# Sharing weight blocks between two token tiles in a two-layer decoder trunk with expert retrieval

## The chip, the cores and the metric

The kernel runs on one core of a Trainium2 chip, in float32. The metric is device time in microseconds; the median of three runs of the kernel before is 3270.77 us (3270.62 to 3274.19).

## The reference

A trunk of two layers over 512 tokens of width 1024. Each layer has a token mixer and a channel mixer, each behind an RMS norm; a last norm closes it.

The mixer projects h with `w_in` into queries, keys and values of three attentions: six heads with forget gates (a cumulative sum of log-sigmoid gates goes into the logits), four latent heads (low-rank queries and keys, rotary part) and six stick-breaking heads. All are causal. Their outputs are normed per group and projected by `w_out`.

The channel mixer retrieves experts: `q = h @ w_query` gives 8 heads x 2 halves of 128, which are scored against 128 keys each; the top 16 of each half, then the top 16 of the 256 sums, name 16 of 16384 experts a head, 128 a token. Then

```
act = einsum('cd,chkd->chk', xi, u[ids])
a = gelu(act) * g                       # g: softmax of the 16 best scores
out = einsum('chk,chkd->cd', a, v[ids])
```

Each token reads 128 rows of 4 KB of u and 128 of v.

## The kernel before, in words

The tokens are four tiles of 128 (P). A step n is one tile in one layer, STEPS = 8; tile n+4 is tile n in layer 1, so its input norm needs the experts of step n added. Every engine has its own program, a straight list in the order that the Python code writes it; all meet only at semaphores.

**Weights.** `w_in`, `w_out` and `w_query` are cut into 16 blocks of up to 384 columns (BLOCKS: fq, fk, fv, cc, sq, sk, sv, wo0 to wo2, wq0 to wq5). SP loads them into a ring of two slots (w_ring), block i+2 when TensorE is done with block i. All 16 are loaded again in each of the 8 steps. `cols_T` uses a block as the stationary side (result transposed, 128 tokens as columns of a product); `rows_of` uses hT as the stationary side and the block's columns as the moving side.

**Step.** `mixer(n)` projects and prepares latent heads and gates; `attention(n)` goes head by head (scores on TensorE, masked in `first` by VectorE, exp on ScalarE, stick-breaking heads with a scan in `second`, transposes and PV on TensorE); `output(n)` norms y and multiplies by wo; `routing(n, g)` does the top-16 work on VectorE for half g (4 of the 8 heads), with `best16` and a one-hot lookup. After half 0 VectorE norms the input of step n+1 (`norm_in`), so that TensorE does fq, fk and fv of step n+1 beside half 1.

**Experts.** POOL gathers with indirect DMAs (L474 for u, L488 for v), each one row of 4 KB for each of 128 tokens: 512 KB. They go into a ring of 16 rows (four groups of four). For u, `dot_rows` on VectorE multiplies each row with the normed h, kept in PSUM in acc (`open_acc`, L1276), into dots (L1288). When 128 dots are there, gelu (ScalarE) and the gates (L1272, VectorE) give coefficients, which are transposed and spread; for v, `sum_rows` on TensorE (L720) sums the rows into acc, which now is the accumulator. `add_experts` (L1293) adds acc to x. So of each tile a u phase and a v phase follow each other, and never overlap, as acc is one.

**Places.** The order of this work among the step's is written down: PLACE_NAMES are points in a step (cc, ..., head1 to head15, y, z, wo, ffn, g0a to g0f, g1a to g1d, last) which all engines pass in the same order, and PHASES[m] says from which place to which the dots of step m (u) and its sums (v) are spread evenly, in groups of four rows, and where acc is added. Before, for m > 0, dots stand from (m+1, cc) to (m+1, head3), sums from (m+1, head7) to (m+1, last), addition at (m+1, last); the dots of step 0 begin at (0, g1b). Step 7 has no step after it: its two phases are the tail.

PSUM tiles are rings as well: pa (two banks, projections and scores), pb (two banks, transposes), yp (attention output and key scores). A `fill` waits until the engine named in the list has emptied the tile before.

Of the kernel before, what the change touches and what calls it, by code (L numbers as in the profile page):

```python
# [19 lines left out]
U32 = mybir.dt.uint32  # L20
# [4 lines left out]
P = 128  # L25
# [46 lines left out]
def BLOCKS_SEEN(n):  # L72
# [4 lines left out]

R = 16
# [14 lines left out]
PLACE_NAMES = (["cc", "sq", "sk", "sv", "cum", "kvup"] + [f"head{i}" for i in HEAD_POINTS] + ["y", "z", "wo", "ffn"]  # L93
               + ["g0" + x for x in "abcdef"] + ["g1" + x for x in "abcd"] + ["last"])
PLACES = [(n, x) for n in range(STEPS) for x in PLACE_NAMES]
# [42 lines left out]
class Places:  # L138
# [5 lines left out]
    def next(self, n, label):  # L144
        assert PLACES[self.i] == (n, label), (PLACES[self.i], n, label)
        self.i += 1
        return n, label

# [29 lines left out]
IN = [("fq", "a"), ("fk", "a"), ("fv", "a")]  # L178

def pa_fills():
    out = [(0, x, e) for x, e in IN]
    for n in range(STEPS):
        out += [(n, x, e) for x, e in [("cc", "v"), ("kf", "v"), ("sq", "a"), ("cum", "v"), ("sk", "a"), ("sv", "a"),
                                       ("qup", "v"), ("kvup", "a")]]
        out += [(n, f"s{i}", "v") for i in range(HEADS)]
        out += [(n, f"wo{i}", "v") for i in range(3)]
        out += [(n, f"wq{i}", "a") for i in range(6)]
        out += [(n + 1, x, e) for x, e in IN if n + 1 < STEPS]
    return out  # L190

def pb_fills():
    out = [(0, "hT0", "v"), (0, "hT1", "v")]
    for n in range(STEPS):
        def at(*labels):
            out.extend((TURN_AT[n, x], "coT", "a") for x in labels if (n, x) in TURN_AT)
        at("cc", "sq")
        out.append((n, "ncT", "v"))
        at("sk")  # L200
        out.append((n, "cqT", "v"))
        at("sv", "cum")
        out += [(n, x, "a") for x in ("qTm", "kTm")]
        at("kvup")
        for i in range(HEADS):
            out.append((n, f"p{i}", "a"))
            if i < FH + MH:
                at(f"head{i}")
        at("y")
        out += [(n, x, "v") for x in ("yT0", "yT1")]  # L210
        at("z", "wo")
        out += [(n, x, "a") for x in ("gT0", "gT1")]
        at("ffn", *["g0" + x for x in "abcdef"])
        out += [(n + 1, x, "v") for x in ("hT0", "hT1") if n + 1 < STEPS]
        at(*["g1" + x for x in "abcd"], "last")
    return out + [(m, "coT", "a") for m in TAIL]

# [3 lines left out]
PY = Ring(1, [(n, x, e) for n in range(STEPS) for x, e in (("y", "v"), ("ks0", "a"), ("ks1", "a"), ("ct", "v"))])  # L221
# [3 lines left out]
def numbered(rows):  # L225
# [4 lines left out]
NORM_NO = numbered([(0, "in")] + [(n, k) for n in range(STEPS) for k in ("lat", "y", "ffn")])  # L230
H_NO = numbered([(0, "in")] + [(n + (k == "in"), k) for n in range(STEPS) for k in ("lat", "y", "ffn", "in")
                               if k != "in" or n + 1 < STEPS])
ROUTE_NO = numbered([(n, g) for n in range(STEPS) for g in range(2)])
# [5 lines left out]
def trunk(nc, x_d, w_blocks, w_in_kf, fgate_b, attn_gT, lat_gT, out_gT, ffn_g, final_g, w_uq, w_ukv, keys_T, u_d, v_d, consts_d, out_d):  # L239
    with ExitStack() as ctx:  # L240
# [9 lines left out]
        hT = sb("hT", [P, KC, P])  # L250
# [6 lines left out]
        qT = sb("qT", [P, 10, P])  # L257
        picked = sb("picked", [P, 3, P])
# [135 lines left out]
        def _(sp):  # L394
# [4 lines left out]
            def other_loads():  # L399
                for t in range(1, TILES):  # L400
                    load(x_all[:, t, :], x_d[0, t * P:(t + 1) * P, :])
# [1004 lines left out]
```

## Time and profile before

| | us |
|---|---|
| median of runs | 3270.77 |
| profiled execution | 3282.37 |
| its span | 3280.6 |
| TensorE busy | 1811.4 (55%) |
| VectorE busy | 2009.0 (61%) |
| ScalarE busy | 344.3 (10%) |
| GpSimd busy | 1951.7 (59%) |
| mean granted TensorE clock | 0.738 of 2.4 GHz |

The span is the time from the first to the last instruction; the profiled execution is one run of the program, with 1.8 us around its span. Busy time is what instructions of an engine took. GpSimd's is the issuing of the gathers.

### The profile page before, as it was taken

All of it is one profiled execution on the core that took longest, in us unless ns stands there. A gap on an engine that the chain in (4) does not pass through costs nothing.

```text
span 3280.6 us, 30492 instructions
## 1 busy us (share of the span) xinstructions
PE 1811.4 (55%) x10528; PEld 1063.5 (32%) x10528; DVE 2009.0 (61%) x4869; ACT 344.3 (10%) x883; POOL 1951.7 (59%) x2064
## 2 busy tenths in 40 slices
PE   7734578426773388721586337843678427760044
PEld 5623235303442145421263213521335204430011
DVE  1398725886177952689236882478726796189800
ACT  1200110002100031000210011000210003100000
POOL 1046665666656765567745666556665666667765
PEclk9766589756897578865798558976589756875578
DMA  6389999999999999999999999999999999999998
GB/s 225 116 336 388 409 397 414 412 410 388 393 413 412 409 383 387 412 412 410 409 389 413 411 410 402 388 413 411 385 392 414 412 410 366 395 410 410 410 410 348
DMA packets 318071, 1273.83 MB, mean 388 GB/s; under 512 B 35808, under 2 KB 37600, under 8 KB 301536
## 3 DMA queue, kind: packets, MB, share of 16 engines
q0 software_dynamic: 294912, 1073.87, 82.4%
q1 hardware_dynamic: 23008, 198.03, 14.9%
q8 instruction: 85, 1.39, 0.2%
q14 instruction: 66, 0.54, 0.0%
HBM read 1269.66 MB, written 2.10 MB: 388 GB/s over the span
## 4 chain that ended last, share of the span: by engine, by line
DMA 34%; PE 24%; POOL 19%; DVE 14%; issue 8%; ACT 1%; POOLq 0%; DVEq 0%; ACTq 0%
DMA ring<-in_u_dram,ids 18%; DMA ring<-in_v_dram,ids_T 12%; POOL ring L474 9%; DVE ring L1288 9%; POOL ring L488 9%; PE pa L523 8%; PE acc L720 7%; DMA w_ring<-in_w_blocks_dram 4%; PE pa L534 4%; PE pb L510 2%; PE pa L605 1%; PE yp L626 1%; ACT scr L775 1%; PE pa L552 0%; DVE scr L1190 0%
## 5 line engine op out<-in xcount | busy, mean ns | idle before, releaser
L488 POOL DMA_INDIRECT ring<-in_v_dram,ids_T x1024 | 975.7, 953 | 649.9 <-PE acc L720 354.6
L474 POOL DMA_INDIRECT ring<-in_u_dram,ids x1024 | 965.1, 943 | 656.0 <-issue 279.4
L1288 DVE CUSTOM_DVE_ANT_0 ring<-ring,acc 128x1024 f32<-128x1024 f32 x1024 | 1211.8, 1218 | 78.3 <-DMA ring<-in_u_dram,ids 55.8
L720 PE MATMUL acc<-ring,spread 128*32 128x512 f32 x4096 | 602.5, 721 | 294.2 <-DMA ring<-in_v_dram,ids_T 294.1
L523 PE MATMUL pa<-hT,w_ring 128*128 128x128 f32 x3584 | 442.8, 287 | 32.6 <-DVE scr L1048 13.2
L523 PEld LDWEIGHTS pa<-hT,w_ring 128*128 128x128 f32 x3584 | 429.6, 201 | 71.4 <-issue 44.3
L720 PEld LDWEIGHTS acc<-ring,spread 128*32 128x32 f32 x4096 | 134.8, 123 | 641.7 <-issue 634.3
L534 PE MATMUL pa<-w_ring,hT 128*128 128x384 f32 (+1 forms) x768 | 265.2, 506 | 36.1 <-DMA w_ring<-in_w_blocks_dram 35.3
L510 PE MATMUL pb<-consts,scr 128*128 128x128 f32 (+1 forms) x600 | 139.0, 367 | 217.6 <-DVEq L1097 128.7
L601 PE MATMUL pa<-kT_fox,qT 64*128 64x128 f32 (+3 forms) x96 | 67.6, 805 | 289.6 <-DVE nmax L1113 282.9
L510 PEld LDWEIGHTS pb<-consts,scr 128*128 128x128 f32 (+1 forms) x600 | 91.8, 181 | 353.6 <-DVEq L1097 138.3
L534 PEld LDWEIGHTS pa<-w_ring,hT 128*128 128x128 f32 x768 | 157.4, 210 | 144.5 <-DMA w_ring<-in_w_blocks_dram 46.7
L1199 DVE MAX8 top<-scr 128x8 f32<-128x128 f32 x256 | 52.6, 278 | 214.0 <-ACTq L915 213.4
L1293 DVE TENSOR_TENSOR x_all<-x_all,acc 128x1024 f32<-128x1024 f32 x8 | 9.8, 1221 | 213.5 <-PE acc L720 213.5
L601 PEld LDWEIGHTS pa<-kT_fox,qT 64*128 64x128 f32 x96 | 23.3, 301 | 311.5 <-DVE nmax L1113 291.4
L1183 DVE TENSOR_TENSOR x_all<-x_all,pa 128x384 f32<-128x384 f32 (+1 forms) x24 | 12.2, 510 | 160.4 <-PE pa L534 160.4
L510 PE MATMUL pb<-consts,gel 128*128 128x128 f32 x8 | 3.4, 429 | 165.8 <-DVE gel L1272 165.8
L848 ACT ACTIVATE scr<-scr,nmax 128x128 f32<-128x128 f32 (+3 forms) x80 | 44.8, 560 | 460.0 <-DVE nmax L1113 459.9
L1120 DVE SCALAR_TENSOR_TENSOR scr<-scr 128x128 f32<-128x128 f32 (+3 forms) x48 | 23.8, 497 | 110.1 <-PE pb L510 107.0
L866 ACT COPY scr<-pb 128x128 f32<-128x128 f32 (+3 forms) x128 | 53.9, 421 | 319.0 <-PE pb L510 318.8
L1288 DVE DVE_READ_ACCUMULATOR2_ANT dots<- 128x1 f32 x1024 | 83.8, 82 | 0.0
L605 PE MATMUL pa<-kT_mla,qT 96*128 96x128 f32 (+3 forms) x64 | 42.7, 769 | 66.5 <-DVE nmax L1113 66.5
(142 smaller groups left out, 1598.7 us busy)
## 6 DMA issues: line engine op xcount, KB each, us to landing
w_ring<-in_w_blocks_dram SPq DMA_DIRECT2D x104, 1536.0 KB, 9.3
w_ring<-in_w_blocks_dram SPq DMA_DIRECT2D x24, 1024.0 KB, 8.5
ring<-in_u_dram,ids POOLq DMA_INDIRECT x1024, 14.7
ring<-in_v_dram,ids_T POOLq DMA_INDIRECT x1024, 12.9
x_all<-in_x_dram SPq DMA_DIRECT2D x4, 512.0 KB, 12.6
out_dram<-x_all SPq DMA_DIRECT2D x4, 512.0 KB, 7.7
w_kf<-in_w_in_kf_dram SPq DMA_DIRECT2D x8, 152.0 KB, 11.6
ffn_gain<-in_ffn_g_dram SPq DMA_DIRECT2D x2, 512.0 KB, 11.3
```

What stands on the lines that cost most here:

```text
L474: pool.indirect_dma_start(out=ring[:, u_slot(i, j), :], out_offset=None, in_=u_d, in_offset=bass.IndirectOffsetOnAxis(ap=ids[:, m % 2, i * ...
L488: pool.indirect_dma_start(out=ring[:, v_slot(i, j), :], out_offset=None, in_=v_d, in_offset=bass.IndirectOffsetOnAxis(ap=ids_T[:, m % 2, i ...
L510: mm = nc.tensor.transpose(pb[0:rows, PB.slot(n, label), i * P:(i + 1) * P], s, ident)
L523: mm = nc.tensor.matmul(pa[:, PA.slot(n, label), j * P:(j + 1) * P], block_of(i)[:, c, j * P:(j + 1) * P], hT[:, c, :], start=(c == 0), st ...
L534: mm = nc.tensor.matmul(pa[:, PA.slot(n, label), 0:w], hT[:, c, :], block_of(i)[:, c, :], start=(c == 0), stop=(c == KC - 1))
L601: nc.tensor.matmul(o, qT_fox[r, i // 2, :], kT_fox[r, i // 2, 0:w], start=True, stop=False)
L605: mm = nc.tensor.matmul(o, qT_mla[:, i - FH, :], kT_mla[:, i - FH, 0:w], start=True, stop=True)
L720: mm = nc.tensor.matmul(acc[j * QUAD:(j + 1) * QUAD, c * 512:c * 512 + 512], spread[:, q % 2, j, first:first + QUAD], ring[:, v_slot(i, j) ...
L848: nc.scalar.activation(p, s, ACT.Exp, scale=-1.0, bias=nmax[:, i:i + 1], accum_out=rsum[:, i:i + 1]).then_inc(s_p, 1)
L866: nc.scalar.copy(pt[:, i % 2, 0:w], pb[:, PB.slot(n, f"p{i}"), 0:w]).then_inc(pb_free["a"], 1)
L1199: ins = nc.vector.max(v[:, a:b], s)
L1288: nc.vector.tensor_tensor_reduce(row, row, acc[:], 1.0, 0.0, ALU.mult, ALU.add, dots[:, i * G + j:i * G + j + 1]).then_inc(s_dot, 1)
```

## The change

Steps are grouped by PLAN: steps 0 and 1 alone, then (2, 3), (4, 5) and (6, 7) together. A stage loads the 16 weight blocks once, so they are loaded 5 times. `cols_T` multiplies a block with 128 or 256 columns of hT (which holds two tiles); its results go to PSUM in parts of one bank. `rows_of` and all other work is done for one tile after the other within the stage. Attention of both tiles follows each other, then wo for both, then routing half 0 of both and half 1 of both. The input norm for the next stage now stands after all routing of this one. Buffers hT, qT, stat, best, gsum, ids_f and lat hold two tiles; `picked` goes into the second tile's queries.

The places get a tile number, and PHASES is a table of its own for each step. Steps 6 and 7 have no entry: they are the tail (TAIL).

```diff
+PLAN = [(0,), (1,), (2, 3), (4, 5), (6, 7)]
+def places_of(ts):
+    return (["norm", "fk", "fv", "cc", "sq", "sk", "sv"]
+            + [f"{x}{t}" for t in range(len(ts)) for x in ("cum", "kvup")]
+            + [x for t in range(len(ts)) for x in [f"head{i}.{t}" for i in HEAD_POINTS] + [f"y{t}", f"z{t}"]]
+            + ["wo", "ffn"]
+            + [f"g{g}{x}{t}" for g in range(2) for t in range(len(ts)) for x in "abcd"] + ["last"])
...
-PHASES = {m: ((m + 1, "cc") if m else (0, "g1b"), (m + 1, "head3"), (m + 1, "head3"), (m + 1, "head7"), (m + 1, "last"))
-          for m in range(STEPS - 1)}
+PHASES = {
+    0: ((1, "norm"), (1, "head3.0"), (1, "head3.0"), (1, "head7.0"), (2, "fv")),
+    1: ((2, "cc"), (2, "head5.1"), (2, "head5.1"), (2, "head9.1"), (2, "g1a1")),
+    2: ((2, "g1c1"), (3, "sv"), (3, "sv"), (3, "kvup0"), (3, "head1.1")),
+    3: ((3, "head3.1"), (3, "ffn"), (3, "ffn"), (3, "g0b0"), (3, "last")),
+    4: ((4, "norm"), (4, "sv"), (4, "sv"), (4, "kvup0"), (4, "head1.1")),
+    5: ((4, "head3.1"), (4, "ffn"), (4, "ffn"), (4, "g0b0"), (4, "last")),
+}
...
+def last_fill(ts, label):
+    if label in ("fq", "fk", "sq", "sk") or label.startswith("wq"):
+        i = int(label[2:]) + 10 if label.startswith("wq") else BLOCK_FILLS.index(label)
+        return ts[0], f"{label}.{len(parts_of(ts, i)) - 1}"
+    return ts[-1], label
...
                     if i >= WSLOTS:
-                        sp.wait_ge(pa_full, PA.full(n, BLOCK_FILLS[i - WSLOTS]))
+                        sp.wait_ge(pa_full, PA.full(*last_fill(ts, BLOCK_FILLS[i - WSLOTS])))
...
-            def cols_T(n, i, label):
+            def cols_T(ts, i, label):
+                T = len(ts)
+                weights(ts[0], i)
+                for k, cs in enumerate(parts_of(ts, i)):
+                    lab = f"{label}.{k}"
+                    fill(ts[0], PA, "pa", pa_free, lab)
+                    for j in cs:
+                        o = (j - cs[0]) * T * P
+                        for c in range(KC):
+                            mm = nc.tensor.matmul(pa[:, PA.slot(ts[0], lab), o:o + T * P],
+                                                  block_of(i)[:, c, j * P:(j + 1) * P],
+                                                  hT[:, c, 0:T, :].rearrange("p t n -> p (t n)"),
+                                                  start=(c == 0), stop=(c == KC - 1))
+                    mm.then_inc(pa_full, 1)
```

On TensorE, mixer and routing of a stage read (mixer shortened to its order):

```diff
+            def mixer(ts):
+                for n in ts: ...                       # transposes of the normed input, hT
...
+                cols_T(ts, 0, "fq")
+                rows("norm")
+                cols_T(ts, 1, "fk")
+                rows("fk")
+                for n in ts:
+                    rows_of(n, 2, "fv")
+                rows("fv")
...
+                for j in range(3):
+                    for n in ts:
+                        pe.wait_ge(pb_free["v"], PB.done(n, "yT1"))
+                        rows_of(n, 7 + j, f"wo{j}")
+                rows("wo")
...
+                query(2)
+                for t in range(len(ts)):
+                    key_scores(t, 0)
+                query(3)
+                rows("g0c0")
+                query(4)
+                rows("g0d0")
+                query(5)
+                if len(ts) == 2:
+                    for x in "abcd":
+                        rows(f"g0{x}1")
+                rows("g1a0")
+                key_scores(0, 1)
+                for x in "bcd":
+                    rows(f"g1{x}0")
+                if len(ts) == 2:
+                    rows("g1a1")
+                    key_scores(1, 1)
+                    for x in "bcd":
+                        rows(f"g1{x}1")
```

ScalarE copies the keys of the second tile after the queries of wq5 (`queries(5)`, then `key_scores(1, 0)`). VectorE's order of a stage:

```diff
+            for s, ts in enumerate(PLAN):
+                mixer(ts)
+                for t, n in enumerate(ts):
+                    attention(t, n)
+                output(ts)
+                for g in range(2):
+                    for t, n in enumerate(ts):
+                        routing(t, n, g)
+                for t, n in enumerate(ts):
+                    hand_over(t, n)
+                after = PLAN[s + 1] if s + 1 < len(PLAN) else ()
+                for t, n in enumerate(after[:1]):
+                    norm_in(t, n)
+                    norm_out(t, n)
+                rows("last")
+                for t, n in enumerate(after[1:], 1):
+                    norm_in(t, n)
+                for n in ts:
+                    crossed(n)
```

## Rows read from the trace of the kernel before

**Rows 1.** The page: busy time of the engines, GB/s in 40 slices, DMA packets.
```profile
PE 1811.4 (55%) x10528; PEld 1063.5 (32%) x10528; DVE 2009.0 (61%) x4869; ACT 344.3 (10%) x883; POOL 1951.7 (59%) x2064
...
GB/s 225 116 336 388 409 397 414 412 410 388 393 413 412 409 383 387 412 412 410 409 389 413 411 410 402 388 413 411 385 392 414 412 410 366 395 410 410 410 410 348
DMA packets 318071, 1273.83 MB, mean 388 GB/s; under 512 B 35808, under 2 KB 37600, under 8 KB 301536
```

**Rows 2.** The page's DMA issues: what, queue, count, KB each, us to landing.
```profile
w_ring<-in_w_blocks_dram SPq DMA_DIRECT2D x104, 1536.0 KB, 9.3
w_ring<-in_w_blocks_dram SPq DMA_DIRECT2D x24, 1024.0 KB, 8.5
...
w_kf<-in_w_in_kf_dram SPq DMA_DIRECT2D x8, 152.0 KB, 11.6
```

**Rows 3.** Windows: us, busy PE, PEld, DVE, ACT, POOL, clock, DMA share, GB/s.
```profile
196.73:388.12 191.39, 67.31 (x255) 45.98 (x254) 177.56 (x355) 11.91 (x36) 123.68 (x132) 0.61 1.00 401
388.12:595.00 206.88, 161.30 (x1075) 89.71 (x1075) 84.95 (x309) 28.95 (x76) 119.13 (x126) 0.89 1.01 406
602.46:777.53 175.07, 53.99 (x194) 33.47 (x192) 160.74 (x292) 11.54 (x33) 118.05 (x127) 0.57 1.03 411
...
995.39:1171.04 175.65, 61.16 (x203) 35.08 (x201) 161.32 (x291) 12.50 (x33) 118.16 (x127) 0.58 1.03 411
1171.04:1384.89 213.85, 172.44 (x1154) 101.25 (x1153) 95.39 (x310) 36.66 (x76) 121.75 (x125) 0.89 0.99 392
...
2942.01:3105.97 163.96, 0.00 (x0) 0.00 (x0) 156.28 (x258) 1.61 (x3) 120.87 (x130) 0.51 1.03 410
3105.97:3272.31 166.34, 84.66 (x513) 19.04 (x513) 6.34 (x19) 6.70 (x18) 107.65 (x115) 0.81 0.99 397
```

**Rows 4.** Timeline of VectorE, first and eighth dot start of step 0.
```profile
198.06 1.22 DVE L1288 CUSTOM_DVE_ANT_0 ring<-ring,acc 128x1024 f32<-128x1024 f32 x1
...
206.05 1.22 DVE L1288 CUSTOM_DVE_ANT_0 ring<-ring,acc 128x1024 f32<-128x1024 f32 x1
```

**Rows 5.** A window with the dots (L1288) alone: us, busy DVE, clock, DMA.
```profile
602.46:777.53 175.07, 152.30 (x256) 0.57 1.03 411
```

**Rows 6.** Timeline of TensorE: one block of wq; the wo blocks of step 0.
```profile
881.49 5.63 PE L523 MATMUL pa<-hT,w_ring 128*128 128x128 f32 x48
...
109.40 15.82 PE L534 MATMUL pa<-w_ring,hT 128*128 128x384 f32 x45 [0.78 <-DVE hT L1174]
```

**Rows 7.** Window of routing half 0 of step 0, columns as in Rows 3.
```profile
153.80:182.90 29.10, 15.63 (x138) 15.25 (x136) 28.19 (x119) 2.50 (x5) 0.00 (x0) 0.82 0.47 177
```

**Rows 8.** Timeline of the v phase of step 1: gates, sum, y, wo, routing.
```profile
777.53 0.29 DVE L1272 TENSOR_TENSOR gel<-gel,gates 128x128 f32<-128x128 f32 x1 [2.28 <-ACT gel L961]
...
796.14 1.92 PE L720 MATMUL acc<-ring,spread 128*32 128x512 f32 x16
...
843.11 0.82 DVE L1153 TENSOR_TENSOR scr<-yp,rinv 128x640 f32<-128x640 f32 x1 [10.42 <-PE yp L626]
...
855.07 10.59 PE L534 MATMUL pa<-w_ring,hT 128*128 128x384 f32 x32
...
905.69 1.64 DVE L1199 MAX8 top<-scr 128x8 f32<-128x128 f32 x8 [27.14 <-ACTq L915]
```

**Rows 9.** Timeline of VectorE from the addition to the next opening of acc.
```profile
987.93 1.22 DVE L1293 TENSOR_TENSOR x_all<-x_all,acc 128x1024 f32<-128x1024 f32 x1 [7.89 <-PE acc L720]
...
995.39 1.29 DVE L1276 SCALAR_TENSOR_TENSOR acc<-x_all,scales,ffn_gain 128x1024 f32<-128x1024 f32 x1 [0.16 <-DVE fl L1051]
```

**Rows 10.** Groups by form, attention on VectorE: count, busy us, mean ns, idle before.
```profile
L1113 DVE CUSTOM_DVE_ANT_0 scr<-pa,consts 128x384 f32<-128x384 f32 x20 | 10.6, 554 | 14.1 <-PE pa L605 14.1
...
L1133 DVE TENSOR_TENSOR_SCAN scr<-consts,scr 128x512 f32<-128x512 f32 x12 | 14.7, 1224 | 0.4
L1133 DVE TENSOR_TENSOR_SCAN scr<-consts,scr 128x384 f32<-128x384 f32 x12 | 11.5, 957 | 0.4
...
L1135 DVE TENSOR_TENSOR scr<-scr 128x384 f32<-128x384 f32 x12 | 6.7, 558 | 0.4
```

More of the change, by code:

```diff
@@ L175, in before, with parts_of @@
         return None if i < 0 else (self.fills[i][2], self.done(*self.fills[i][:2]))
-IN = [("fq", "a"), ("fk", "a"), ("fv", "a")]
-def pa_fills():
[L182 to L189, printed above, removed]
+def parts_of(ts, i):
+    chunks = list(range(BLOCKS[i][2] // P))
+    most = SEQ // P // len(ts)
+    return [chunks[k:k + most] for k in range(0, len(chunks), most)]
@@ L200, in pb_fills @@
         at("sk")
[L201 to L214, printed above, removed]
@@ L215, in pb_fills @@
-        at(*["g1" + x for x in "abcd"], "last")
+        out += [(n, x, "v") for n in ts[1:] for x in ("ncT", "cqT")]
+        at("sv")
+        for t, n in enumerate(ts):
+            at(f"cum{t}")
+            out += [(n, x, "a") for x in ("qTm", "kTm")]
+            at(f"kvup{t}")
+        for t, n in enumerate(ts):
+            for i in range(HEADS):
+                out.append((n, f"p{i}", "a"))
+                if i < FH + MH:
+                    at(f"head{i}.{t}")
+            at(f"y{t}")
+            out += [(n, x, "v") for x in ("yT0", "yT1")]
+            at(f"z{t}")
@@ L216, in pb_fills @@
+        at("wo")
+        out += [(n, x, "a") for n in ts for x in ("gT0", "gT1")]
+        at("ffn", *[f"g{g}{x}{t}" for g in range(2) for t in range(len(ts)) for x in "abcd"], "last")
     return out + [(m, "coT", "a") for m in TAIL]
@@ L731, in _, with rows @@
             places = Places()
-            def rows(n, label):
-                at = places.next(n, label)
+            def rows(label):
+                at = places.next(label)
                 if at in TURN_AT:
@@ L742, in _, with step @@
             pe.sem_inc(s_mm, GROUPS)
-            enter(0)
-            cols_T(0, 0, "fq")
-            cols_T(0, 1, "fk")
-            rows_of(0, 2, "fv")
-            for n in range(STEPS):
-                mixer(n)
-                attention(n)
-                output(n)
-                routing(n)
-                rows(n, "last")
-                crossed(n)
+            def step(ts):
+                mixer(ts)
+                for t, n in enumerate(ts):
+                    attention(t, n)
+                output(ts)
+                routing(ts)
+                rows("last")
+                for t, n in enumerate(ts):
+                    crossed(t, n)
+            for ts in PLAN:
+                step(ts)
             for m in TAIL:
@@ new lines, in attention, with output @@
+                places(f"y{t}")
+                places(f"z{t}")
+            def output(ts):
+                places("wo")
+                for t, n in enumerate(ts):
+                    act.wait_ge(pa_free["v"], PA.done(n, "wo2"))
+                    squares(x_all[:, n % TILES, :], stat[:, t, 0:1], junk).then_inc(s_ss, 1)
+                    act.wait_ge(s_ss, NORM_NO[n, "ffn"])
+                for t, n in enumerate(ts):
+                    rsqrt(NORM_NO[n, "ffn"], stat[:, t, 4:5], stat[:, t, 8:9])
@@ L964, in _, with places @@
             order = Places()
-            def places(n, label):
-                at = order.next(n, label)
+            def places(label):
+                at = order.next(label)
                 if at in WEIGH_AT:
@@ L1195, in best16 @@
+                rows("ffn")
             def best16(src, vals, idx):
@@ L1304, in _, with rows @@
             places = Places()
-            def rows(n, label):
-                at = places.next(n, label)
+            def rows(label):
+                at = places.next(label)
                 if at in GATE_AT:
```

824 lines of the change are left out of this document (437 added, 387 removed).

## The prediction

> **What bounds the kernel now.** I read the slices of the page first. [rows 1] show 410 GB/s in most slices after the first three: the transfers fill the span, while no engine is busy over 61%. Then the DMA issues [rows 2]: one pass over the weights is 13 blocks of 1536 KB, 3 of 1024 KB and 152 KB, 23.75 MB (1 KB is 1024 bytes), made 8 times. The rest is rows of the expert tables, 128 gathers of 512 KB for u and 128 for v per tile.
>
> Third, windows cut by phase [rows 3]. The work on a tile's experts alternates: from opening acc to the gate weights 128 dots on VectorE, from there to the addition 128 row sums on TensorE. acc serves both, so the phases of all eight tiles stand in one line. An undisturbed u phase takes 163.96 us (1.281 us a gather), an undisturbed v phase 166.34. In the middle of the kernel a u phase takes about 175, a v phase 207 to 214, at 385 to 411 GB/s. So a step of 392 us is nearly all DMA, of which a pass of weights is 23.75 MB / 411 GB/s = 57.8 us.
>
> Fourth, the slack of the two consumers. Back-to-back dots start 1.142 us apart ((206.05-198.06)/7) [rows 4]. 128 of them take 146 us, so a u phase leaves VectorE 18 us, plus what weights take of the DMA, for other work. Beyond this, VectorE is the bound. In the u phase of tile 1 dots are 152 of 161 busy us [rows 3, 5]: other work 8 us. That's what the present placement achieves. The ring has 16 rows, so a consumer may stop for 16 x 1.281 = 20 us before gathers dry up.
>
> **What goes.** Three passes of weights: 3 x 57.8 = 173 us of DMA, if DMA stays the bound. TensorE saves little: a block in 128-column products takes 5.63 us a tile [rows 6], 24 products of 256 columns are the same columns, some 10.3 against 11.1 us. As TensorE isn't the bound, I count nothing for it.
>
> The queues: SP now calls a block when both tiles are done with the one two before it. A load lands 9.3 us after its issue [rows 2], the pair works 10.3 us on the block between, so loads stay hidden, and where a stretch is short of DMA work they fill it. POOL's order of gathers, u before v and tile after tile, is the same; only the ring's slots come free later where VectorE or TensorE is late.
>
> **What comes: phase by phase.** A paired stage does the projections, attention, output and routing of two tiles in a row, but its dots and sums still come one tile at a time, and the order on each engine is fixed. I take each phase as the later of DMA (1.281 us a gather, 3.83 us a block) and consumer.
>
> *Start.* Dots of tile 0 now begin only after routing of both halves, hand-over, norm and transposes. A half of routing is 29.1 us of VectorE [rows 7]; before, the ids of half one were ready at 183 and acc opened at 197. Now: 183 + 29 + 4 (gates) + 8 (norm, transposes, latency) = 224.5. 16 rows have landed; 112 x 1.281 + 7 blocks x 3.83 from the first freed slots at 230 give the gate weights at 404 (before 388).
>
> *v of tile 0.* Its last four groups of sums stand behind the norm, fq, fk and fv of the pair (2,3). In before fq, fk and fv ran beside routing half two; now they start after it. Keys of half two arrive 152 us into the phase, +3, +29 routing, +8 gates and norm = 192. Then on TensorE transposes and the second tile's norm (9), fq 10.3, fk 10.3, fv 2 x 5.4, four sums of 1.9 [rows 6, 8]: ends at 242 where 207 was [rows 3]. Then cc and kf of both tiles stand before the first dot: 15 us where 7.5 were [rows 9]. Opened at 661.
>
> *u of tile 1* lies beside the mixer of both tiles, all attention of tile 2 and three head places of tile 3. VectorE: 146 dots; two mixers 11 and 13 of waits (sk is 10.3 us on TensorE with one group of dots to cover it); attention at 384 keys: a stick-breaking head is 4 x 0.56 + 0.96 = 3.2, six of them and ten of 0.6 [rows 10] = 25; y with its round trips some 9.5 (843.1 to 855.1 less the sums there) [rows 8]; six heads of tile 3 and waits for TensorE at the low clock 15; opening and gelu 4. Sum 225. DMA needs 164 + 15. So 45 us are lost to VectorE. Gate weights at 886.
>
> *v of tile 1 up to the opening of tile 2* is the dearest stretch. Before, wo starts 77.5 us after the gate weights and routing at 128 [rows 8]. Now wo takes two tiles (28 against 16), ffn norm and transposes two tiles, wq0 to wq2 27.5 against 14.5: routing begins near 155. Four halves of routing follow each other on VectorE, and the first dot of tile 2 stands at g1c1, inside the fourth. The second half-routing waits also for the keys that ScalarE copies only after wq5 (192: wq3 to wq5 27.5, their sums 6, a copy). So: 192 + 29 + 29, 1 for the addition, 20 of the fourth = 271. The DMA has 128 gathers and 9 blocks, 195 us. Lost: 76. Opened at 1157.
>
> *u of tile 2:* 146 dots, rest of routing 9, gates of two tiles, norms and transposes 14, the parts of mixers before sv 15, opening and gelu 4 = 188. DMA 164 + 23 = 187. At 1345.
>
> *v of tile 2,* beside short attention (128 keys) and nearly no weights: 116 rows still to land x 1.281 + 1 block + tail = 158, opened 4 later. At 1507.
>
> *u of tile 3:* 146 dots, attention of tile 5 from head 3 (256 keys) 18, y 10.5; output: six row products on TensorE, 31 us (first block slow: 15.8 us for three blocks at [rows 6]) with only two groups of dots, 9 us, before VectorE needs them: 22; two ffn norms with round trips 8; opening and gelu 4. 208, DMA 175. At 1715.
>
> *v of tile 3,* beside routing: VectorE starts routing 31 in, halves end at 60, 98, 127, 156 (the third and fourth wait for keys in part), 7 for gates and norm; DMA 148 + 17 = 166. Then addition, norm of tile 7, transposes 13: 180. At 1895.
>
> *Tiles 4 and 5* repeat this in the last stage. u4: DMA 173 + gelu 3 = 176. v4: 169 + 6 to the opening (384 keys, TensorE chain below the DMA) = 175. u5: as u3 with 512 keys, attention 29 + 2 instead of 18 = 221. v5: no blocks for a next stage, 164. Acc opens for tile 6 at 2631.
>
> *Tail.* Tiles 6 and 7 both have nothing left beside them: 2 x (164 + 166.3) + 1.3 = 662 [rows 3]. In before only tile 7 had. Last addition 3293, with the last norm and store 8.3 more [rows 3]: span 3301.3. Before: 3280.6.
>
> By differences: the DMA saves 173; lost are start 16, v0 and its opening 42, u1 45, v1 76, u3 33, u5 46, small gaps; before's own gaps in the middle, some 78 us (the span less 103 us idle at start and end and less 1273.8 MB / 411), go in part. I go by the sum of the phases, not by these differences. The profiled execution took 3282.4, 1.8 over its span, and lay 11.6 above the median of 3270.8: 3301.3 + 1.8 - 11.6 = 3292, +0.6%.
>
> **Unknown costs, from both sides.** The wait in v1 for routing: at least 195 (DMA hides it), at most 290 (waits for keys in full, four halves and sums in between); I take 271 as each part has a row. Output beside dots: 9 (as the overlap in before, where sums covered it) to 34 each, twice; taken 22. Stalls of attention behind TensorE: 0 to 15 in u1 and u5 each; taken some 5. 256-column products: -3 to +3 us a block in a phase where they matter (v1, wq0 to wq5); taken at none. Full rate of the DMA in v2 to v5: before's v windows held 385 to 406 GB/s, that would add up to 4 x 5; taken 0. Gathers and loads contend as before.
>
> **Rivals.**
> A. DMA stays the bound nearly everywhere, as slices at 410 GB/s suggest: 3282.4 - 173 - 11.6 = 3098. Against it: dots alone fill 146 of 164 us, and three u phases now carry 58 to 75 us of other VectorE work where 8 stood. The Trainium skill, "SBUF — State Buffer", section "A bandwidth-pool intuition that's wrong (but worth ruling out)", says that "HBM is almost always your end-to-end bottleneck". By it, fewer bytes are that much less time: this rival. Its figure for HBM is about 358 GB/s a core; the trace's 411 is higher, and the trace decides.
> B. Routing of the pair overlaps better than I order it: keys come earlier, and v1 to the opening takes 200 to 215 (saves 60), v0's end 220 (saves 22): 3292 - 82 = 3210. For it: TensorE is idle 45%. It decides from 21 us saved on: if acc opens for tile 2 less than 250 us after the gate weights of tile 1, the kernel is faster. Against it: VectorE runs all four halves, 116 us, in order, and nothing starts them before wo of both tiles.
> C. As forecast, and TensorE stays long at its low level in u phases: the granted clock is 0.56 to 0.61 there [rows 3], near 1.2 GHz. Projections and output that now lie there (46 us a stage, 31 at wo) would stretch by a third to a half, 10 to 15 us in each of u1 to u5: 3292 + 60 = 3352. Against: the three output blocks at 109 us took 15.8, not 30 [rows 6], so the clock rises within a block.
>
> **Chances.** Forecast (its own range 3255 to 3325) 0.55; A 0.07; B 0.22; C 0.16. 0.2% of 3271 is 6.5 us, about what a measurement of this kernel tells from no change. Of the forecast's share 0.08 lies below 3264, 0.09 within, 0.38 above; A and B are faster, C is slower but for 0.01: faster 0.37, same 0.10, slower 0.53. Range: 3185 to 3350 leaves out A, the lowest of B and the worst of C.
>
> **What would show it.** Weight blocks 80 instead of 128, total 1202.6 MB: sure. Right: the mean GB/s of the span falls from 388 to about 365; dips near 620 to 660 us, 850 to 1160 us (deepest), and beside the output of the pairs (4,5) and (6,7); VectorE idle for the products of wo there; TensorE's low share rises in u phases; last two tiles 662 us at 410 GB/s. Wrong if the stretch from the gate weights of tile 1 to the opening of tile 2 is under 250 us, if u phases beside attention hold 411 GB/s, or if acc opens for tile 6 before 2600.

## The result, and the profile after

The kernel after takes 3359.25 us (median of 4 runs, 3355.13 to 3362.92), the kernel before 3270.69 us (4 runs, 3270.16 to 3274.19): ratio 1.0268, 95% interval 1.025 to 1.0286. It is slower by some 89 us. The forecast was 3292 with a range to 3350: the sign was right, the time lies 67 us above the forecast and 9 above the range.

The page of the kernel after, with the same parts as [rows 1] and [rows 2]:

```profile
span 3357.0 us, 27791 instructions
...
PE 1837.2 (55%) x9184; PEld 1029.6 (31%) x9184; DVE 1998.0 (60%) x4904; ACT 348.3 (10%) x921; POOL 1960.6 (58%) x2064
...
GB/s 220 133 249 412 409 411 411 255 369 297 276 323 339 270 366 412 409 409 409 340 271 405 379 412 411 396 409 362 333 274 339 409 410 409 409 409 410 410 411 341
DMA packets 310718, 1202.43 MB, mean 358 GB/s; under 512 B 34992, under 2 KB 36400, under 8 KB 300336
...
w_ring<-in_w_blocks_dram SPq DMA_DIRECT2D x65, 1536.0 KB, 9.1
...
w_ring<-in_w_blocks_dram SPq DMA_DIRECT2D x15, 1024.0 KB, 5.2
```

The weight blocks fell from 128 to 80, the bytes by 71.4 MB. Yet the span grew by 76.4 us, because the mean rate fell from 388 to 358 GB/s. No engine has much more work than before (PE 1837 for 1811 us, DVE 1998 for 2009, POOL 1961 for 1952). What was lost is time in which the DMA ran below 411 GB/s: slices 8 to 15 (590 to 1260 us), 20 and 21, 28 to 31. From slice 32 on, the last two tiles run at 410.

The same cut by phase (opening of acc, L1417; gate weights, L1413; addition, L1434) is the view that tells where. "u1" is the u phase of tile 1, from the opening to the gate weights; "v1" is its v phase, from the gate weights to the addition. Windows of the kernel after: us, busy PE, PEld, DVE, ACT, POOL, granted clock, DMA share, GB/s. They are u1, v1, the wait for routing, u2, v2, u3, v3, u5, v5, u6:

```profile
648.28:873.53 225.25, 154.27 (x460) 96.27 (x459) 191.17 (x382) 44.28 (x110) 122.44 (x128) 0.59 0.86 322
873.53:1112.42 238.89, 192.46 (x1098) 112.97 (x1096) 122.83 (x427) 38.73 (x88) 121.85 (x127) 0.91 0.84 325
1112.42:1134.13 21.71, 0.09 (x1) 0.00 (x0) 21.08 (x106) 0.31 (x1) 1.86 (x2) 0.50 0.45 175
1134.13:1333.38 199.25, 95.52 (x359) 70.74 (x359) 174.22 (x339) 14.57 (x44) 118.47 (x125) 0.70 0.92 359
1333.38:1503.35 169.97, 117.13 (x656) 38.66 (x656) 20.74 (x80) 22.27 (x79) 119.65 (x128) 0.81 1.03 409
1505.30:1707.53 202.23, 78.99 (x265) 56.36 (x266) 175.13 (x334) 25.78 (x72) 122.56 (x128) 0.59 0.94 358
1707.53:1904.23 196.70, 138.89 (x807) 68.28 (x805) 117.72 (x493) 14.58 (x40) 121.98 (x127) 0.85 0.95 371
2281.43:2493.80 212.37, 106.09 (x348) 73.70 (x347) 186.24 (x334) 34.27 (x72) 122.73 (x127) 0.58 0.89 332
2493.80:2686.65 192.85, 138.96 (x812) 69.21 (x810) 116.25 (x487) 13.13 (x36) 119.56 (x124) 0.87 0.93 361
2689.31:2851.61 162.30, 0.00 (x0) 0.00 (x0) 155.22 (x257) 1.60 (x3) 121.84 (x131) 0.50 1.03 409
```

Against [rows 3] the u phases beside a mixer or an output went from 175 us to between 199 and 225, and with them the rate from 411 GB/s to between 322 and 359. v phases before tile 6 vary from 170 (no weights, no routing: the DMA's own pace at 409 GB/s) to 239. Phase by phase, with "v+" the stretch from the gate weights to the next opening:

| us | open0 | u0 | v0+ | u1 | v1+ | u2 | v2+ | u3 | v3+ | u4 | v4+ | u5 | v5+ | tiles 6, 7 |
|---|---|---|---|---|---|---|---|---|---|---|---|---|---|---|
| predicted | 224.5 | 179.5 | 257 | 225 | 271 | 188 | 162 | 208 | 180 | 176 | 175 | 221 | 164 | 662 |
| measured | 217.0 | 184.5 | 246.8 | 225.3 | 260.6 | 199.3 | 171.9 | 202.2 | 207.4 | 182.6 | 183.9 | 212.4 | 195.5 | 659.4 |

The dear stretches came as forecast or a little cheaper. v3+ and v5+ did not: 27 and 32 us more. v2+ and v4+, 10 and 9 us more, are smaller misses of the same sign. Inside v3, windows of 15 us from its start (the first begins 7.5 us ahead of it):

```profile
1715.00:1730.00 15.00, 15.00 (x86) 10.74 (x85) 0.00 (x0) 1.08 (x4) 4.27 (x5) 1.00 0.65 247
1730.00:1745.00 15.00, 12.76 (x74) 11.20 (x73) 7.73 (x49) 1.82 (x4) 3.22 (x4) 1.00 0.85 338
1745.00:1760.00 15.00, 15.00 (x86) 10.74 (x85) 14.51 (x60) 1.08 (x4) 6.49 (x6) 1.00 0.59 202
1760.00:1775.00 15.00, 15.00 (x90) 10.24 (x92) 6.30 (x12) 1.54 (x6) 8.98 (x10) 1.00 1.00 378
1775.00:1790.00 15.00, 8.43 (x64) 1.86 (x55) 13.24 (x75) 1.52 (x4) 10.91 (x12) 0.84 1.02 413
```

And TensorE's timeline there: start, us, operation, idle before it:

```profile
1699.44 12.44 PE L567 MATMUL pa<-hT,w_ring 128*128 128x256 f32 x48 [0.68 <-ACT hT L993]
...
1711.82 10.53 PE L567 MATMUL pa<-hT,w_ring 128*128 128x256 f32 x48
1722.28 3.64 PE L793 MATMUL acc<-ring,spread 128*32 128x512 f32 x32
1725.85 7.17 PE L567 MATMUL pa<-hT,w_ring 128*128 128x256 f32 x32
...
1739.17 10.53 PE L567 MATMUL pa<-hT,w_ring 128*128 128x256 f32 x48
1749.63 3.64 PE L793 MATMUL acc<-ring,spread 128*32 128x512 f32 x32
1753.20 10.63 PE L567 MATMUL pa<-hT,w_ring 128*128 128x256 f32 x48
1763.76 3.64 PE L793 MATMUL acc<-ring,spread 128*32 128x512 f32 x32
1767.33 7.17 PE L567 MATMUL pa<-hT,w_ring 128*128 128x256 f32 x32
...
1786.12 3.64 PE L793 MATMUL acc<-ring,spread 128*32 128x512 f32 x16 [6.33 <-DMA ring<-in_v_dram,ids_T]
```

TensorE has almost no gap until 1780, and the products for two tiles (7.2 to 10.6 us a block) stand before and between the sums. The first two groups of sums start 15 us after the gate weights and are done after 18; the next two start only 42 us after. A ring of 16 rows, which covers 20 us, is full, POOL gathers 4 to 6 rows in 15 us instead of 12, and the DMA falls to 200 to 340 GB/s for 45 us. When TensorE is through, at 1780, the sums wait for the DMA: the rows follow at their own pace, late by what the head lost. From 1780 to the end of v3 this is TensorE's only wait (us in total, times, longest):

```profile
PE acc L793 <- DMA ring<-in_v_dram,ids_T: 55.6, 23, 6.3
```

So routing on VectorE, which runs beside it, does not hold that part of v3. No phase-wide sum shows it: over v3 TensorE is busy 139 of 197 us.

### The profile page after: what moved, and what is told of

It is laid out like the page before. It is cut to its first block, busy times and chain, and to the rows that moved or that the text cites. A ratio compares the mean times of both kernels' runs of the same rounds, so it can differ in the third digit from the quotient of the medians.

```text
span 3357.0 us, 27791 instructions
## 1 busy us (share of the span) xinstructions
PE 1837.2 (55%) x9184; PEld 1029.6 (31%) x9184; DVE 1998.0 (60%) x4904; ACT 348.3 (10%) x921; POOL 1960.6 (58%) x2064
## 4 chain that ended last, share of the span: by engine, by line
DVE 29%; PE 25%; DMA 20%; POOL 17%; issue 8%; ACT 1%; DVEq 0%; POOLq 0%; ACTq 0%
DVE ring L1429 17%; POOL ring L529 12%; DMA ring<-in_v_dram,ids_T 11%; DMA ring<-in_u_dram,ids 9%; PE pa L567 8%; PE acc L793 5%; PE pa L579 5%; POOL ring L515 4%; PE pb L551 2%; PE pa L671 1%; PE pa L670 1%; DVE top_i L1348 1%; PE yp L695 1%; DVE scr L1352 1%; DVE pos L1348 1%
## 5 line engine op out<-in xcount | busy, mean ns | idle before, releaser
L1429 DVE CUSTOM_DVE_ANT_0 ring<-ring,acc 128x1024 f32<-128x1024 f32 x1024 | 1199.3, 1217 | 49.6 <-DMA ring<-in_u_dram,ids 34.0
L793 PE MATMUL acc<-ring,spread 128*32 128x512 f32 x4096 | 640.5, 759 | 412.9 <-DMA ring<-in_v_dram,ids_T 412.9
L567 PE MATMUL pa<-hT,w_ring 128*128 128x256 f32 (+1 forms) x2240 | 430.6, 356 | 29.7 <-DVE scr L1171 21.9
L567 PEld LDWEIGHTS pa<-hT,w_ring 128*128 128x128 f32 x2240 | 380.1, 205 | 86.0 <-issue 38.4
L793 PEld LDWEIGHTS acc<-ring,spread 128*32 128x32 f32 x4096 | 142.7, 128 | 844.4 <-issue 837.5
L551 PE MATMUL pb<-consts,scr 128*128 128x128 f32 (+1 forms) x600 | 148.3, 386 | 298.3 <-ACT scr L954 168.1
L1434 DVE TENSOR_TENSOR x_all<-x_all,acc 128x1024 f32<-128x1024 f32 x8 | 9.8, 1221 | 393.9 <-PE acc L793 393.9
L1254 DVE CUSTOM_DVE_ANT_0 scr<-pa,consts 128x128 f32<-128x128 f32 (+3 forms) x80 | 38.2, 489 | 157.1 <-PE pa L671 108.4
L670 PE MATMUL pa<-kT_fox,qT 64*128 64x128 f32 (+3 forms) x96 | 57.0, 685 | 56.0 <-DVE nmax L1254 53.4
## 6 DMA issues: line engine op xcount, KB each, us to landing
ring<-in_v_dram,ids_T POOLq DMA_INDIRECT x1024, 11.6
```

Of the source, the lines that this page charges most:

```text
L551: mm = nc.tensor.transpose(pb[0:rows, PB.slot(n, label), i * P:(i + 1) * P], s, ident)
L567: mm = nc.tensor.matmul(pa[:, PA.slot(ts[0], lab), o:o + T * P], block_of(i)[:, c, j * P:(j + 1) * P], hT[:, c, 0:T, :].rearrange("p t n - ...
L670: nc.tensor.matmul(o, qT_fox[t][r, i // 2, :], kT_fox[r, i // 2, 0:w], start=True, stop=False)
L793: mm = nc.tensor.matmul(acc[j * QUAD:(j + 1) * QUAD, c * 512:c * 512 + 512], spread[:, q % 2, j, first:first + QUAD], ring[:, v_slot(i, j) ...
L1429: nc.vector.tensor_tensor_reduce(row, row, acc[:], 1.0, 0.0, ALU.mult, ALU.add, dots[:, i * G + j:i * G + j + 1]).then_inc(s_dot, 1)
```

## The experiments

Kernel before, timed beside them: 3276.3 us for *thin*, *late*, *early* and *single*, 3290.5 for *thin15*, *thinwo*, *halfdots* and *halfsums* (one run each time), 3275.8 for *both* and *singleless* (median of 7), 3274.7 for *sl_halfsums*. Where no number of runs is given, the variant ran once. Phases are compared with those of the kernel after, unless another is named. Phases that an edit leaves alone came out up to 5 us apart from one profile to the next (v2 170 to 175, v1+ 256 to 261), so smaller differences of one phase are not read.

**thin.** Is the head of v3 and v5 TensorE's? In the last two paired stages wq3 to wq5 take 2 of 8 products; those queries are incomplete.

```
-                        for c in range(KC):
+                        for c in (0, KC - 1) if ts[0] >= 4 and i >= 13 else range(KC):
```

> The kernel after, but in the stages (4,5) and (6,7) the products of wq3, wq4 and wq5 take only 2 of their 8 chunks of the inner dimension (part of the queries is left out). Theory P (the first six groups of sums of tiles 3 and 5 stand in TensorE's list between the products of wq1 to wq5, 10.5 us each, so the ring of 16 rows is full and the DMA dries up): TensorE loses some 21 us of work before sum group 6, and the v phases of tiles 3 and 5 fall from 196.7 and 192.9 us to 175 to 180, the time from 3359 to about 3325. Rival Q (these phases are long because VectorE's routing and its waits for keys hold the chain): the v phases stay within 5 us, time 3350 or more. Rival R (the DMA itself is slower beside routing): no change either.

3335.06 us. v3 189.0 (196.7), v5 182.0 (192.8): 8 and 11 us less, where I expected 13 to 22. The place is right, but the blocks ahead of wq3 count too.

**thin15.** The same from wq1 on (`i >= 11`).

> The kernel after, but in the stages (4,5) and (6,7) the products of wq1 to wq5 take only 2 of 8 inner chunks (part of the queries left out). The run with wq3 to wq5 thinned gave 189 and 182 us for the v phases of tiles 3 and 5, where after has 197 and 193. Theory P2 (the first sum group waits for wq1, so the full ring stands for 15 us, and wq2 to wq5 bunch what follows): first sums 8 us earlier, wq2 5 shorter: v phases 177 to 181 and 170 to 174, which is the DMA's floor of 164 for the gathers and 17 or 10 for blocks; time about 3315. Rival Q2 (the rest is the wait for keys and routing): v phases as in the run before, 189 and 182.

3324.71 us. v3 179.2, v5 170.1: 17 and 23 us less. v5 is now where v2 is, at the DMA's pace of 408 GB/s, as its window shows:

```profile
2479.83:2649.84 170.01, 105.28 (x651) 39.00 (x649) 115.87 (x487) 13.07 (x36) 120.04 (x126) 0.86 1.02 408
```

So what v5 takes beyond v2 comes from the products in its head. It is not the whole miss against the forecast: v3+ and v5+ are still 189.9 and 172.7 us here, where 180 and 164 were forecast, as v2+ and v4+ are late too.

**late.** Is it enough to move work of the phases? Sums of v2, v4 end at later heads, dots and sums of tiles 3, 5 start later.

```
-    2: ((2, "g1c1"), (3, "sv"), (3, "sv"), (3, "kvup0"), (3, "head1.1")),
-    3: ((3, "head3.1"), (3, "ffn"), (3, "ffn"), (3, "g0b0"), (3, "last")),
+    2: ((2, "g1c1"), (3, "sv"), (3, "sv"), (3, "kvup0"), (3, "head9.1")),
+    3: ((3, "head11.1"), (3, "g0a0"), (3, "g0a0"), (3, "g0c0"), (3, "last")),
```

(and the same for tiles 4 and 5)

> The kernel after with other places: sums of tiles 2 and 4 reach on to head9.1, dots of tiles 3 and 5 run from head11.1 to g0a0, their sums from g0c0 to last. So wq0 and wq1 lie beside dots, and no sum group waits for them. Theory P: v phases of tiles 3 and 5 from 197 and 193 to about 182 and 178, their u phases from 202 and 212 to 185 to 195 (heads 3 to 9 leave them, more dots cover wo), v of tiles 2 and 4 unchanged within 5 us as they are DMA-bound (170, 181). Time about 3300. Rival: the chain of the stage is fixed and only the borders move: what u loses v gains, time within 10 us of 3359.

3341.34 us. u3 195.1, u5 204.5 (7 and 8 less), v3 192.1, v5 186.8, but v4 190.7 (9 more). Moving the borders moves the loss; a part stays gone (18 us of time, neither the 59 that I expected nor the rival's under 10).

**early.** Is v0's end with the opening of tile 1 a matter of places? Sums of tile 0 end at the stage's last place, dots of tile 1 start at the next norm.

```
-    0: ((1, "norm"), (1, "head3.0"), (1, "head3.0"), (1, "head7.0"), (2, "fv")),
-    1: ((2, "cc"), (2, "head5.1"), (2, "head5.1"), (2, "head9.1"), (2, "g1a1")),
+    0: ((1, "norm"), (1, "head3.0"), (1, "head3.0"), (1, "head7.0"), (1, "last")),
+    1: ((2, "norm"), (2, "head5.1"), (2, "head5.1"), (2, "head9.1"), (2, "g1a1")),
```

> The kernel after with other places: sums of tile 0 end at (1, last) as in the kernel before, and dots of tile 1 begin at (2, norm), beside fq, fk, fv and cc of the pair. Theory (the last four sum groups stood behind 31 us of projections on TensorE): gate weights of tile 0 to the opening of tile 1 falls from 246.8 to about 207, u of tile 1 stays VectorE-bound at 225 to 230, later phases the same: time about 3322. Rival (the stage's serial chain of routing, norm and projections sets it, wherever sums stand): u of tile 1 grows by what the stretch before loses, time within 10 us of 3359.

3354.96 us, too near 3359.25 for one run to tell apart. v0+ falls by 41, from 246.8 to 205.4, and u1 rises by 36, from 225.3 to 261.0. So the end of u1 hardly moves with the beginning of its dots: the stage's chain of routing, norm and mixers sets it, as the rival said.

**both** is *late* and *early* together, for the time.

> The kernel after with the places of the runs late and early together (sums of tile 0 to last, dots of tile 1 from norm; sums of tiles 2 and 4 to head9.1, dots of tiles 3 and 5 from head11.1 to g0a0). Alone they gave 16 and 6 us by the last gate weights. If placement gains add up: 3333 to 3340. Rival (a paired stage's chain is one and moving borders only shifts waits): 3340 or more. Either way slower than the kernel before by 1.9 to 2.3%.

3331.79 us (4 runs, 3329.03 to 3333.47), ratio to the kernel before 1.0176, interval 1.0159 to 1.0193. The best of the paired variants that compute everything, and still 1.8% slower; under the 2% from which a change is called slower.

**halfdots.** What bounds the u phases? The dots of tiles 1, 2, 3 and 5 are taken over 512 of 1024 columns (scores of these tiles incomplete); DMA and TensorE keep their work.

```
-                    nc.vector.tensor_tensor_reduce(row, row, acc[:], 1.0, 0.0, ALU.mult, ALU.add,
+                    cw = 512 if m in (1, 2, 3, 5) else D
+                    nc.vector.tensor_tensor_reduce(row[:, 0:cw], row[:, 0:cw], acc[:, 0:cw], 1.0, 0.0, ALU.mult, ALU.add,
```

> The kernel after, but the dots of tiles 1, 2, 3 and 5 take 512 of the 1024 columns (half of these dot products is left out; transfers as before). A dot should take some 0.6 instead of 1.14 us, 69 us a phase. Theory V (VectorE is the bound of these u phases): u of tile 1 falls from 225 to 185 to 195 (DMA needs 179), u2 from 199 to about 187, u3 and u5 from 202 and 212 to 180 to 190, time about 3359 - 95 = 3265. Rival D (the DMA or the chain between engines is the bound, dots only fill its gaps): each falls by less than 10 us, time above 3320.

3268.49 us. u1 192.6 (225.3), u2 179.5 (199.3), u3 180.2 (202.2), u5 179.6 (212.4): 107 us less in the four, at 380 to 394 GB/s; 91 us less in time. In u2 VectorE now waits for rows (us in total, times, longest), where it waited 6.7 us in the kernel after:

```profile
DVE ring L1430 <- DMA ring<-in_u_dram,ids: 52.0, 62, 3.8
```

VectorE's queue is the bound of these phases.

**thinwo.** Output in the last two paired stages with 2 of 8 products (their outputs incomplete).

```
-                for c in range(KC):
+                for c in (0, KC - 1) if n >= 4 and 7 <= i <= 9 else range(KC):
```

> The kernel after, but in the stages (4,5) and (6,7) the output projection takes 2 of 8 inner chunks (part of w_out left out). Theory W (in the u phases of tiles 3 and 5 VectorE waits some 20 us for TensorE's six products of wo with only two groups of dots as cover): these u phases fall from 202 and 212 to 182 to 188 and 193 to 198, time about 3325. Rival (VectorE's own work or the DMA sets these phases): under 5 us each.

3327.88 us. u3 190.2, u5 201.5: 12 and 11 us less. A smaller part of u3 and u5 is VectorE waiting for wo on TensorE. In u3 of the kernel after, the six wo products and VectorE's wait for them read:

```profile
1651.26 29.75 PE L579 MATMUL pa<-w_ring,hT 128*128 128x384 f32 x96
...
DVE x_all L1325 <- PE pa L579: 17.2, 5, 4.6
```

**halfsums.** Row sums of tiles 1, 3, 5 over half the columns, but for their first and last group (these sums incomplete).

```
-                for c in range(2):
+                for c in range(1 if m in (1, 3, 5) and 0 < i < GROUPS - 1 else 2):
```

> The kernel after, but the sums of tiles 1, 3 and 5 take one half of the columns in all groups but the first and last (half of the expert output is left out; transfers as before). A group should take 1 instead of 1.9 us on TensorE. Theory T (TensorE is the bound of v of tile 1 until routing starts, 145 us with 18 groups, and at the head of v3 and v5): gate weights of tile 1 to the opening of tile 2 falls from 261 to about 245, v3 and v5 by 3 to 6 us, time about 3335. Rival C (VectorE's and ScalarE's round trips set the stretch): within 5 us each, time 3350 or more.

3347.52 us. v1+ 251.2, where unchanged v1+ of *thin*, *thin15*, *thinwo* measured 255.7 to 256.1: some 5 us less, at the edge of the spread; v3 195.8, v5 188.8 (1 and 4 less, no more than the spread). The sums themselves are not what holds v3: TensorE's other work in its head is (*thin15*). In v1+ the halved sums bought 5 of the 16 us that I expected.

**single.** No pairs at all, in the new code.

```
-PLAN = [(0,), (1,), (2, 3), (4, 5), (6, 7)]
+PLAN = [(n,) for n in range(STEPS)]
```

(places of tiles 1 to 5: dots from (m+1, cc) to (m+1, head5), sums from (m+1, head9) to (m+2, fv))

> The kernel after's order of work with every step alone (128 columns a product, 8 passes of weights, places as for tile 0: sums end at fv of the step after next, dots from cc to head5). It shows what the new order costs without sharing. Theory O (norm and fq to fv after both halves of routing instead of beside half 1): each of six borders costs 25 to 40 us against the kernel before, time 3430 to 3510. Rival N (the order costs nothing, all loss lies in pairing): start 16 us later only, time 3285 to 3300.

3308.46 us beside 3276.29: +32, of which the opening of tile 0 takes 17 (214.0 for 196.7). Neither expectation held: the time lies 8 us above the range of the one (only the start costs) and 122 below that of the other (each border costs). Its windows, v2 and the u phase ahead of it, columns as above:

```profile
1019.70:1193.80 174.10, 68.28 (x231) 42.00 (x229) 162.34 (x296) 14.95 (x39) 119.05 (x127) 0.57 1.03 411
1193.80:1407.80 214.00, 170.75 (x1125) 97.64 (x1123) 95.35 (x311) 34.27 (x72) 123.84 (x126) 0.86 0.99 393
```

So the kernel after, against *single*, gives pairing by itself. u1 to u5 together 1021.7 for 867.5 us (+154); v0+ to v5+ 1266.1 for 1330.5 (-64); from the opening of tile 6 to the end 667.7 for 709.3 (-42); start and u0 +2. Together +50, as the spans: 3357.0 for 3306.7. Pairing gives back 106 us in the v phases and the tail, where weights no longer come, and pays 154 in the u phases. How a loss splits between u and v also hangs on the places (*early* moved some 40 us across one border); their sum does less (*both* took 27 us off).

**singleless.** Would fewer bytes be worth their DMA time without pairs? *single*, but steps 3, 5 and 7 load an eighth of each weight block and compute with wrong weights.

```
+                    part = w if ts[0] in (3, 5, 7) else KC * w
```

> The kernel of the run single (new order, every step alone, 3308 us), but steps 3, 5 and 7 load one eighth of each weight block and use what the slot held else (wrong weights): 3 passes x 23.6 MB x 7/8 = 62 MB less, the saving of the sharing without its pairing. Theory S (with steps alone the DMA is the bound, so bytes are worth 411 GB/s; the pairs of the kernel after lose it again in VectorE's and TensorE's stretches): 151 us less at most; each of these stages is 392 us with 335 of gathers, VectorE busy 255, so 120 to 151 less: 3157 to 3190. Rival (without these loads VectorE or TensorE binds single steps as well): less than 80 us, 3230 or more.

3254.45 us (4 runs, 3252.77 to 3257.34), ratio to before 0.9937, interval 0.992 to 0.9953; 54 us below *single* for 62 MB, which at 411 GB/s are 151 us. The same two windows:

```profile
1018.69:1180.67 161.98, 65.74 (x231) 41.34 (x229) 157.60 (x295) 14.93 (x39) 115.84 (x124) 0.59 0.99 392
1180.67:1397.10 216.43, 174.68 (x1125) 98.83 (x1123) 95.13 (x312) 34.28 (x72) 124.54 (x129) 0.83 0.91 351
```

By rate and length, each of the two moves 8 MB less, 20 us at 411 GB/s. The u phase saves 12 of them (174.1 to 162.0), down to where VectorE is busy 158 of 162 us. The v phase saves none: 216 for 214, at 351 instead of 393 GB/s; those of tiles 4 and 6 save 5 and 4, no more than the spread. In *single* this phase sat at 99% of the DMA and at another bound at once.

**sl_halfsums.** Which bound? *singleless* with half of the columns in the row sums of every tile.

> The kernel of single steps with an eighth of each weight block loaded in steps 3, 5 and 7 (those outputs are computed from wrong weights), and with the value sums of all tiles between the first and the last group taken over 512 of 1024 columns only. It runs against the same kernel with full sums (3254 us; its v phases lasted 207 to 216 us with TensorE busy 175 of 216). Theory: TensorE's own in-order work bounds the v phases. Each of a tile's 32 groups saves about 0.93 us of it, some 30 us a tile, of which those in a v phase count: v phases of 185 to 195 us and a time of 3120 to 3180 us where the DMA does not take over (159 us a v phase at 75 MB and 411 GB/s is its floor there, and the sum over the kernel about 2950). Rival: the round trips between the engines in the chain of a step set those phases, and the halved sums change them by under 8 us each: a time above 3220 us.

3218.12 us. v phases 197 to 209 (207 to 216) for tiles 0 to 5, 3 to 10 less each, about as the rival said and not the 20 to 30 of the theory. TensorE's work in v2 fell by 26 us, the phase by 9.5:

```profile
1167.99:1374.90 206.91, 148.60 (x885) 92.89 (x883) 95.37 (x312) 34.38 (x72) 122.79 (x129) 0.78 0.93 364
```

So TensorE's volume is a small part of the bound. The chain of waits through this v phase (start, us, what) tells what the rest may be. From 1186 to 1238 it is GpSimd issuing gathers, 1.24 us apart, and a landing; then:

```profile
1238.96 10.52 PE pa L577 x32
...
1250.52 3.71 PE pa L577 x16
...
1264.18 5.55 PE pa L565 x48
...
1278.14 3.78 PE pa L565 x32
...
1285.74 1.66 DVE top L1343 x8
...
1342.33 1.23 DVE qT L1385
...
1351.23 7.96 PE pa L565 x48
...
1366.63 10.78 DMA w_ring<-in_w_blocks_dram
1377.45 5.43 PE pa L577 x16
```

From wo (L577, 1239) to fv (1377) one link waits for the next: output 15 us, queries and keys 18, both halves of routing on VectorE 58 (1285.7 to 1343.6), then the next step's norm and blocks, one of them waiting 10.8 us for its load. 136 of the phase's 207 us lie on this stretch of the chain, with TensorE, VectorE and the DMA each partly idle. That the step's serial chain sets this phase is read from this trace and not shown by a run: none shortened a link of it or moved the place where the sums end, and how much of the rest is still the DMA or GpSimd's issuing stays open.

## Why the prediction was right or wrong

**Bytes.** Right: 80 blocks, 1202.4 MB, 358 GB/s mean (I said 365).

**VectorE as the bound of the u phases.** Right, and shown: u1 225.3 for 225, u2 199 for 188, u3 202 for 208, u5 212 for 221, and *halfdots* took 107 us out of the four. u2 was 11 too low. Its dots alone take:

```profile
1134.13:1333.38 199.25, 147.90 (x256) 0.70 0.92 359
...
DVE scr L1171 <- PE pa L579: 8.4, 1, 8.4
```

That leaves 51 us for VectorE's other work and its waits, where my terms came to 42; one wait for TensorE, in a mixer, is 8.4 us of it. Which term was too small is not shown further. That u1 came out to 0.3 us is in part luck, as its terms add up to 223.5 and not 225.

**Routing four halves in a row.** Right, as far as the trace tells: v1+ 260.6 for 271, at 325 GB/s and then 175. In it, the first two halves started at 144.5 and 180 us after the gate weights, where I had 155 and 192, so 10 us came back. Against *single*, where routing is two halves, v1+ is 37 us longer (223.3); no run took a single link out of this stretch. v0+ came to 246.8 for 257; *early* showed that moving the opening mostly hands the time to u1.

**v3 and v5 as the DMA's time: this step failed.** I had worked out "DMA 148 + 17 = 166", then the addition and the norm, 180, and for v5 "no blocks for a next stage, 164". Measured were 207.4 and 195.5, 59 us more. Two things in it were wrong.

The first is the rule. I took the later of DMA and consumer over the whole phase, where TensorE needs its 139 us in a fixed order and most of the other work at the start. The price of a block that I had used for v1 (10.3 us for two tiles) would have given it: between the gate weights and the fifth group of sums stand four blocks and the end of a fifth, 43 us, and the ring hides 20. Taking most of these products away (*thin15*) gave back 17 us in v3 and 23 in v5, 40 of the 59.

The second is the term 148, which stands in v2 to v5 alike: 116 rows still to land. Of v2's 128 gathers 13 had been issued at the gate weights, and by the 11.6 us from issue to landing only about 4 had landed (an estimate from the start times of the gathers), so some 124 were still to come. v2, at 409 GB/s and with no weight block issued in it, took 170.0 us where I had 158 to the addition with one block, and [rows 3] had the undisturbed phase at 166.34. v2+ missed by 10 us, v4+ by 9, and with *thin15* v3+ and v5+ still by 10 and 9. No run isolates this term; that the four agree is what speaks for it. The four stretches together missed by 78 us; all others together came out 22 us short of the forecast, which hid part of it.

**The sum.** The phases cost 55.7 us more in span (3357.0 for 3301.3). Some of the working is loosely added: the terms of the start give 400 where I wrote 404, those of v0's end 240 for 242, the DMA's need in v1 198 for 195. None of this bears on the miss. To the timed median another 11.6 come: I had subtracted the amount by which the profiled run of before lay above its median, and after's profiled run (3358.8) lay at its median (3359.3). The profiled run of a single kernel is a bad guide to an offset: here a correction of 0 would have been right, and the forecast 3303.

**Rivals.** A, the DMA as bound everywhere, fell by 261 us. The Trainium skill, "SBUF — State Buffer", section "A bandwidth-pool intuition that's wrong (but worth ruling out)", says that "HBM is almost always your end-to-end bottleneck", and sets HBM against SBUF there. The windows at 410 GB/s look so, but 71 MB less came with 89 us more; and unpaired, with 62 MB less, 54 us less instead of 151 (*singleless*). B, routing overlapping better, fell: 260.6 is above its 250. C was nearest in time (3352), for another reason: it wanted 10 to 15 us in each u phase from a low clock; u1, u3 and u5 came at 0.58 to 0.59 as they do in before (0.56 to 0.61), and u3 and u5 were 6 and 9 under my forecast, not over. The six wo products in u3 took 29.75 us where I had 31, so they were not stretched, and VectorE's 17.2 us of waiting for them lie under my 22. *halfdots* gives the u phases to VectorE. I had given C 0.16; that its time was the nearest is luck.

**What would have mended the range.** Two terms stood in several phases each, the order at the head in two and the 116 rows in four, so their errors added instead of cancelling.

## What to carry to other kernels

Where a stretch shows the DMA near its top rate, ask in the same window what the serial chain and the consumers need: if they end at the same time, fewer bytes buy only the part in which the DMA was alone (here a third: 54 of 151 us). Halving loads by processing two tiles per weight block doubles the length of each uninterruptible piece on the in-order engines. Price it by the order of the first instructions of a phase against the depth of the prefetch ring, not by the sum over the phase. And count rows as ahead only when they have landed, not when they are issued.

## What the runs showed of the hardware

- The 24 products of a block with 256 columns, fp32, take 10.53 us, and with 128 columns 5.63 us ([rows 6]); the trace shows each product as two records, hence x48. Twice 5.63 less 6%: sharing a weight block saves loads and little else on TensorE.
- A load of 1024 KB landed 5.2 us after issue (8.5 in [rows 2]), one of 1536 KB 9.1 (9.3). Why the shorter one gained more is not shown.
- The DMA holds 409 to 411 GB/s both with weight loads beside the gathers (u2 of *single*, 411) and without (u6, 409), as long as the consumers free the ring's slots in time. Below that, here, the rate is the ring's and not the memory's: 202 GB/s with DMA share 0.59 at 1745 us, between two windows of 338 and 378.
- GpSimd starts a gather 1.235 us after the one before at the earliest, in every trace, and 1.24 us is the usual distance, as in u6:

```profile
2750.21 0.94 POOL L515 DMA_INDIRECT ring<-in_u_dram,ids  x1 [0.31 <-issue]
2751.46 0.94 POOL L515 DMA_INDIRECT ring<-in_u_dram,ids  x1 [0.30 <-issue]
2752.70 0.94 POOL L515 DMA_INDIRECT ring<-in_u_dram,ids  x1 [0.30 <-issue]
```

So 128 gathers take at least 159 us to issue, where the undisturbed phases last 162 to 167. What is called the DMA's own pace above is, in stretches of gathers alone, within 3% of this second bound (1.281 against 1.24 us a gather), and no run tells the two apart.
